# Gated linear recurrence in both directions: products shared by the two directions, and a head as one unit of the schedule

## What was changed

The levels 32, 16 and 8 are computed for both directions at once: keys and queries of the two directions stand in complementary halves of each block, one product gives both, and one mask (the old one or its transpose) takes both. The level of 64 (B0, B1) has keys and queries scaled for each direction, and one product after B1. The blocks of 8 (D0, D1) and the states (I0, I1) stay one for each direction. So a head has eight products. AT is set to zero by GpSimd, where a masked multiplication wrote it before. A head is one unit in the order. At its end stand the gates of both directions of the next head, the forward prefix sums before the copy of the output, and the backward prefix sums after the transposed y. The ring has seven buffers in place of five; the forget gates have one buffer for each direction, and no longer two that alternate by head.

```diff
-L64, INTER, L32, L16, L8, DK, DQ = range(7)
-ITEM_LEVEL = {L64: 64, L32: 32, L16: 16, L8: 8}
-ITEM_BUF = {L64: 2, INTER: 3, L32: 4, L16: 0, L8: 1, DQ: 2, DK: 3}
-
-USES = [(d, i) for d in range(2) for i in (L64, L32, INTER, L16, L8, DK)] + ["o", "yT"]
+D0, B0, I0, B1, I1, L32, L16, L8, D1 = range(9)
+NI = 9
+DIRECTION = {D0: 0, B0: 0, I0: 0, B1: 1, I1: 1, D1: 1}
+ITEM_LEVEL = {L32: 32, L16: 16, L8: 8}
+KEYS = {D0: 0, B0: 2, B1: 2, I0: 4, I1: 4, L32: 5, L16: 0, L8: 2, D1: 5}
+QUERIES = {D0: 1, B0: 3, B1: 3, L32: 6, L16: 1, L8: 3, D1: 6}
+SIG_BUF = {0: 4, 1: 0, "q": 1, "g": 0}
+CLAMP_BUF = {0: 4, 1: 6}
+NORM_BUF, Y_BUF = 6, 5
+NRING = 7
+
+USES = [D0, I0, B1, I1, L32, L16, L8, D1, "o", "yT"]
 NU = len(USES)
+MASK = {D0: 0, B1: 1, L32: 2, L16: 3, L8: 4, D1: 5}
 BANKS = [(0, 4), (4, 4), (8, 2)]
...
+    def head(h):
+        last = h == RH - 1
...
-        proj = lambda i: [((h, ("p", n - NP_STEPS)) if n >= NP_STEPS else (h + 1, ("p", n))) for n in ps[i] if n >= NP_STEPS or h + 1 < RH]
-        o = here(*([("z_last",)] if h == RH - 1 and d == 0 else [])) + here(("post", d, L64)) + proj(0) + here(("prod", d, L64), ("pre", d, L32), ("post", d, INTER), ("kt", d)) + proj(1)
-        o += here(("pre", d, L16), ("post", d, L32), ("fin", d, L64)) + proj(2)
-        o += here(("prod", d, L32), ("pre", d, L8), ("post", d, L16)) + following("sig")
-        o += here(("fin", d, L32)) + proj(3) + here(("prod", d, INTER), ("pre", d, DK), ("post", d, L8), ("pre", d, DQ))
-        o += here(("fin", d, INTER)) + following("fk") + proj(4) + here(("prod", d, L16), ("post", d, DK), ("post", d, DQ))
-        o += following("logf") + here(("fin", d, L16)) + proj(5) + here(("prod", d, L8))
-        o += here(("fin", d, L8)) + proj(6) + here(("prod", d, DK))
-        if d == 0:
-            return o + proj(8) + following("scan") + here(("fin", d, DK)) + following("etot") + proj(7) + [(nh, ("pre", nd, L64)), (nh, ("pre", nd, INTER))]
-        o += ([] if last else [(nh, ("q",))]) + here(("g",)) + ([] if last else [(nh, ("q_ln",))]) + here(("g_ln",), ("fin", d, DK))
-        o += [(h + 1, ("p", n)) for n in tail[0] if not last] + (halves[24:] if last else []) + here(("prod_o",))
-        o += following("scan", "etot") + ([] if last else [(nh, ("q_sig",))]) + here(("g_sig",), ("fin_o",)) + here(("gate",), ("norm",))
-        o += [(h + 1, ("p", n)) for n in tail[1] if not last]
-        o += ([] if last else [(nh, ("pre", nd, L64)), (nh, ("pre", nd, INTER))])
-        return o + here(("y",), ("prod_y",), ("fin_y",)) + [(h + 1, ("p", n)) for n in tail[2] if not last]
...
+        o += here(("prod", D0), ("pre", I0), ("post", B0), ("fin", D0)) + proj(2) + here(("g_clamp",), ("post", I0), ("kt", 0)) + proj(1)
+        o += here(("prod", I0), ("s_e", "g"), ("pre", B1), ("s_l", "g"), ("s_x", "g"), ("fin", I0), ("pre", I1)) + proj(4)
+        o += here(("post", B1), ("gate",), ("prod", B1), ("pre", L32), ("post", I1), ("fin", B1)) + proj(2) + here(("kt", 1)) + proj(1)
+        o += here(("prod", I1), ("post", L32), ("pre", L16), ("fin", I1)) + proj(2) + begun(6)
+        o += here(("prod", L32), ("post", L16), ("pre", L8), ("fin", L32)) + proj(2) + begun(8)
+        o += here(("prod", L16), ("post", L8), ("pre", D1), ("fin", L16)) + following(("clamp", 0), ("clamp", "q")) + proj(2) + begun(8)
+        o += following(("clamp", 1), ("s_e", 0), ("s_e", "q"), ("s_e", 1))
+        o += here(("prod", L8), ("post", D1)) + following(("s_l", 0), ("s_l", "q"), ("s_l", 1)) + here(("fin", L8)) + following(("s_x", 0)) + proj(3) + begun(6)
+        o += following(("s_x", "q"), ("s_x", 1), ("fk", 0)) + here(("prod", D1)) + following(("q_sig",), ("logf", 0)) + here(("fin", D1)) + following(("fk", 1)) + proj(1)
+        o += here(("prod_o",)) + following(("scan", 0), ("etot", 0), ("pre", D0), ("pre", B0), ("logf", 1)) + here(("fin_o",))
+        o += proj(2) + here(("norm",)) + following(("post", D0)) + here(("y",)) + proj(1) + here(("prod_y",), ("fin_y",)) + following(("scan", 1), ("etot", 1)) + proj(2)
...
-        ps0 = [[0], [1], [2], [3], [4], [5], [], [9, 10], [6, 7, 8]]
-        if h == 0:
-            ps0[0:2] = [[NP_STEPS + n for n in range(18, 21)], [NP_STEPS + n for n in range(21, NP_STEPS)] + [0, 1]]
-        o += unit(h, 0, ps0, None) + unit(h, 1, [[11], [12], [13], [14], [15], [16], []], [[17, 18, 19], [20, 21], [22, 23, 24]])
+        o += head(h)
...
                 elif kind == "fk":
-                    dve.wait_ge(f_exp, n2 + 1)
-                    steps.link(dve, TT(r4, r4, z, ALU.mult))
-
+                    d = tok[1]
+                    r, z = sig_buf(h, d), gates[:, d, :]
+                    dve.wait_ge(f_exp, 2 * h + d + 1)
+                    steps.link(dve, TT(r, r, z, ALU.mult))
                     TS(z, z, oml[:, d, h:h + 1], lb[:, d, h:h + 1], ALU.mult, ALU.add).then_inc(f_ready, 1)
+                    steps.link(dve, TS(kk[:, d, :], r, oml[:, d, h:h + 1], None, ALU.mult))
                 elif kind == "scan":
-                    if n2:
-                        dve.wait_ge(post, 7 * n2)
-                    steps.link(dve, TS(k, r4, oml[:, d, h:h + 1], None, ALU.mult))
-                    dve.wait_ge(log_f, n2 + 1)
-                    steps.link(dve, TS(r4, z, FLOOR, None, ALU.max))
-                    steps.give(nc.vector.tensor_tensor_scan(X[:, :], restart[:, :], z, 0.0, ALU.mult, ALU.add))
-                    steps.link(dve, nc.vector.tensor_tensor_scan(X8[:, :], restart[:, :], r4, 0.0, ALU.mult, ALU.add))
+                    d = tok[1]
+                    z, c8, x = gates[:, d, :], ring[:, CLAMP_BUF[d], :], X[:, d, :]
+                    dve.wait_ge(log_f, 2 * h + d + 1)
+                    steps.link(dve, TS(c8, z, FLOOR, None, ALU.max))
+                    steps.give(nc.vector.tensor_tensor_scan(x, restart[:, :], z, 0.0, ALU.mult, ALU.add))
+                    steps.link(dve, nc.vector.tensor_tensor_scan(X8[:, :], restart[:, :], c8, 0.0, ALU.mult, ALU.add))
...
+                    if item in (D0, D1):
+                        d = DIRECTION[item]
+                        rq = ring[:, QUERIES[item], :]
+                        if item == D1:
+                            full(dve, h, L32)
                         b8 = X8[:, :].rearrange("p (b h) -> p b h", h=8)
-                        m = 3 + d
-                        ref = wide(b8[:, :, m:m + 1], 8)
-                        rb = r.rearrange("p (b h) -> p b h", h=8)
-                        TT(rb, b8, ref, ALU.subtract).then_inc(pre, 2)
+                        TT(rq.rearrange("p (b h) -> p b h", h=8), b8, wide(b8[:, :, 3 + d:4 + d], 8), ALU.subtract).then_inc(pre, 1)
+                    elif item in ITEM_LEVEL:
+                        hh = ITEM_LEVEL[item]
+                        for d in range(2):
+                            xb = blocks(X[:, d, :], hh)
+                            ref = wide(reference(X[:, d, :], d, hh), hh)
+                            TT(blocks(rk, hh)[:, :, d, :], xb[:, :, d, :], ref, ALU.subtract)
+                            last = TT(blocks(rq, hh)[:, :, qhalf(d), :], xb[:, :, qhalf(d), :], ref, ALU.subtract)
+                        last.then_inc(pre, 1)
...
+                if h:
+                    full(pool, h - 1, "o")
+                nc.gpsimd.memset(AT[:, :, :], 0.0).then_inc(at_zero, 1)
...
-                        elif d == 1 and i == DK:
+                        mask = maskb[:, MASK[item]:MASK[item] + 1, :].broadcast_to([P, nt, P])
+                        if item == D1:
                             if b:
-                                dve.wait_ge(g_free, 3 * use(h, (d, i)) + b)
-                            steps.link(dve, TT(dtmp[:, 0:nt, :], src, maskf[:, 1:2, :].broadcast_to([P, nt, P]), ALU.mult))
+                                dve.wait_ge(g_free, 3 * use(h, item) + b)
+                            steps.link(dve, nc.vector.copy_predicated(dtmp[:, 0:nt, :], mask, src))
                             last = TT(at, at, dtmp[:, 0:nt, :], ALU.add)
                         else:
-                            j = {(0, L32): 0, (0, L16): 1, (0, L8): 2, (0, DK): 3, (1, L64): 4, (1, L32): 5, (1, L16): 6, (1, L8): 7}[(d, i)]
-                            last = nc.vector.copy_predicated(at, maskb[:, j:j + 1, :].broadcast_to([P, nt, P]), src)
+                            last = nc.vector.copy_predicated(at, mask, src)
```

More of the change, by code:

```diff
@@ L2090, in rec_order @@
[L2090 to L2093, removed]
+        following = lambda *toks: [] if last else [(h + 1, t) for t in toks]
+        steps = iter(range(NP_STEPS))
+        proj = lambda n: [] if last else [(h + 1, ("p", next(steps))) for _ in range(n)]
@@ new lines, in head @@
+        halves = iter([(n, c, k) for n, c in ((0, 0), (0, 1), (1, 0), (1, 1)) for k in range(RH - 1)])
+        begun = lambda n: here(*[("w", *next(halves)) for _ in range(n)]) if last else []
+        o = here(("z_last",)) if last else []
```

(85 more changed lines are left out.)

337 lines of the change are left out of this document (134 added, 203 removed).

## The program it belongs to

```python
        k_fw, lf_fw = gates(zf_fw, lower_bounds[r, 0])
        k_bw, lf_bw = gates(zf_bw, lower_bounds[r, 1])
        o_fw, s_fw = gla_chunk_scan(q, k_fw, v, lf_fw, s0_fw)
        o_bw, s_bw = gla_chunk_scan(flip(q), flip(k_bw), flip(v), flip(lf_bw), s0_bw)
        o = o_fw + flip(o_bw)
...
    def step(S, inp):          # gla_chunk_scan, for each chunk
        b = jnp.cumsum(gc, axis=2)
        inter = jnp.einsum('bhtd,bhde->bhte', qc * jnp.exp(b), S)
        scores = jnp.einsum('bhtd,bhsd,bhtsd->bhts', qc, kc, jnp.exp(rel))
        intra = jnp.einsum('bhts,bhse->bhte', scores, vc)
        S_new = jnp.exp(b_last)[..., None] * S + jnp.einsum(
            'bhsd,bhse->bhde', kc * jnp.exp(b_last[:, :, None, :] - b), vc)
```

## The kernel as it stood

| what | before |
| --- | --- |
| time, median of 3 runs | 4147.64 us (4145.16 to 4153.25) |
| span of the profiled execution | 4147.0 us |
| PE busy in the whole span | 3888.1 us (94%) |
| DVE busy in the whole span | 1740.8 us (42%) |
| ACT busy in the whole span | 1139.7 us (27%) |
| first product of the recurrence starts at | 2073.0 us |
| first and last transpose of y start at | 2204.0 and 3082.2 us |
| granted TensorE clock, 2050 to 2975 us | 1.00 |

### Its profile

How to read it: one execution, slowest core, us unless ns; L and a number is a source line. 1 busy time by engine, 2 the same in 40 slices (tenths; PEclk the granted TensorE clock), 3 DMA queues, 4 the chain that set the end, 5 groups by cost and what they waited for, 6 DMA issues and landing times. The chain is left out here.

```text
span 4147.0 us, 56349 instructions
## 1 busy us (share of the span) xinstructions
PE 3888.1 (94%) x24035; PEld 3136.3 (76%) x24035; DVE 1740.8 (42%) x2860; ACT 1139.7 (27%) x2164; POOL 201.2 (5%) x237
## 2 busy tenths in 40 slices
PE   7999989999799999999899999999879699999998
PEld 3444456654599999997788888888854599999997
DVE  3325457745411111111468788888875411111112
ACT  4010135533211011110444555445534211011112
POOL 1010000000000000000000000000000000000000
PEclk9999989999899999999899999999989899999999
DMA  5432010023888888887210100100223688888886
GB/s 191 142 124 76 16 51 1 1 88 112 279 266 260 258 257 258 252 257 246 67 29 29 30 29 17 35 29 25 81 86 116 208 267 260 258 255 259 254 254 237
DMA packets 507896, 617.88 MB, mean 149 GB/s; under 512 B 17282, under 2 KB 467508, under 8 KB 501632
## 3 DMA queue, kind: packets, MB, share of 16 engines
q1 hardware_dynamic: 482400, 518.89, 38.6%
q0 software_dynamic: 21984, 84.77, 7.3%
q10 hardware_dynamic: 3264, 10.63, 0.6%
HBM read 561.08 MB, written 53.15 MB: 148 GB/s over the span
## 5 line engine op out<-in xcount | busy, mean ns | idle before, releaser
L1866 PEld LDWEIGHTS moe_pgu<-step_hnT,expert_w 128*128 128x128 f32 x8192 | 1115.3, 190 | 20.3 <-issue 20.3
L1866 PE MATMUL moe_pgu<-step_hnT,expert_w 128*128 128x160 f32 x8192 | 1123.4, 300 | 7.1 <-DVE moe_hT L2013 4.0
L2013 DVE TENSOR_TENSOR moe_hT<-moe_sg,moe_pgu 128x160 f32<-128x160 f32 x256 | 81.9, 321 | 970.4 <-PE moe_pgu L1866 960.3
L1878 PE MATMUL moe_pol<-expert_w,moe_hT 128*128 128x256 f32 x2048 | 457.5, 381 | 2.4 <-DVE moe_hT L2013 1.0
L1934 ACT ACTIVATE moe_sg<-moe_pgu 128x160 f32<-128x160 f32 x256 | 77.5, 303 | 1307.4 <-PE moe_pgu L1866 1295.6
L2217 PE MATMUL l_psm<-step_hnT,rec_w 128*128 128x256 f32 x1920 | 425.7, 380 | 3.5 <-ACT l_zc L2300 1.9
L1878 PEld LDWEIGHTS moe_pol<-expert_w,moe_hT 128*128 128x128 f32 x2048 | 383.2, 190 | 59.0 <-DVE moe_hT L2013 9.9
L2217 PEld LDWEIGHTS l_psm<-step_hnT,rec_w 128*128 128x128 f32 x1920 | 362.1, 191 | 51.6 <-ACT l_zc L2300 2.3
L2221 PE MATMUL l_psm<-rec_w,step_hnT 128*128 128x256 f32 x1280 | 282.4, 379 | 0.0
L2221 PEld LDWEIGHTS l_psm<-rec_w,step_hnT 128*128 128x128 f32 x1280 | 240.4, 190 | 31.3
L2025 DVE SCALAR_TENSOR_TENSOR moe_ol<-moe_pol,step_gates,moe_gate_f 128x512 f32<-128x512 f32 x64 | 48.0, 750 | 434.6 <-PE moe_pol L1878 434.6
(11 more groups left out here) (445 smaller groups left out, 4436.4 us busy)
## 6 DMA issues: line engine op xcount, KB each, us to landing
expert_w<-in_moe_w_gu SPq DMA_DIRECT2D x256, 1024.0 KB, 10.5
expert_w<-in_moe_w_down SPq DMA_DIRECT2D x128, 1024.0 KB, 13.4
late_w<-in_mod_w POOLq DMA_DIRECT2D x24, 1024.0 KB, 5.2
rec_w<-in_r_w_in SPq DMA_DIRECT2D x40, 512.0 KB, 4.0
scratch_xm<-op_x ACTq DMA_DIRECT2D x20, 512.0 KB, 2.6
scratch_xn<-op_xn POOLq DMA_DIRECT2D x20, 512.0 KB, 5.4
mod_w<-in_mod_w SPq DMA_DIRECT2D x8, 1024.0 KB, 16.5
op_mod<-in_mod_w SPq DMA_DIRECT2D x8, 1024.0 KB, 8.4
```

The costliest lines, as they stand in the source:

```text
L1866: m = nc.tensor.matmul(pgu[2 * (f % 2) + part][:, :], w[j][:, k, (f % 2) * P:(f % 2 + 1) * P], ring[:, k, e % 8, :], start=(k == 0), stop= ...
L1878: m = nc.tensor.matmul(pol[q // 2][:, (q % 2) * SW:(q % 2 + 1) * SW], hT[:, k, 0:CL], w[8 + q][:, k, :], start=(k == 0), stop=(k == KD - 1))
L2013: nc.vector.tensor_tensor(hT[:, f, :], sg[:, f % 2, :], pgu[2 * (f % 2) + 1][:, :], ALU.mult).then_inc(multiplied, 1)
```

## Measured

Slower: a run takes 1.2% more time than it did.

The changed kernel takes 4195.3 us (median of 4, 4194.2 to 4199.4) against 4146.9 us before (median of 4, run beside it). The ratio is 1.0117, 95% interval 1.0102 to 1.0131: slower by 48.4 us. The forecast was 4171 us, slower; the way was right, and the loss is twice what was forecast.

The account below looks back on a forecast made before the run. TensorE was taken to bound the recurrence. Some 15 us of new waiting against 9.6 saved loses 37 us over seven heads; the last head wins about 10; sum +25 us, forecast 4171 us, range 4125 to 4203.

Parts of the forecast that it names:

- TensorE sets the pace: In the recurrence TensorE bounds the time: 96 of 100 us busy at a granted clock of 1.00, with VectorE at 82%.
- four of twelve products a head are worth 9.6 us: Four 10-tile products a head go, 2.4 us each: 9.6 us a head, 77 us over eight, if TensorE stays fed.
- The way to y: Head's end, last product to transpose of y: y at about 32 us, TensorE's work about 21 us, a wait of 11.
- The backward sums cost another 7 us: Backward scans and reversals (13 us) precede the first state product's keys: TensorE has 18 us against about 25.
- Some 15 us of new waiting: TensorE's new waits at the head's end and before the first state product, against 9.6 us saved a head.
- +5: Net loss of about 5 us a head: some 15 us of new waiting against 9.6 us saved.
- The last head wins about 10 us: In the last head, where VectorE's chain already sets the pace: about 10 us won, four times a 2.4 us product.
- the sum: Whole kernel: the loss over seven heads and the last head's gain come to +25 us.
- 37 over seven: Loss of 37 us over the seven heads that have projections to fill with, about 5 us a head.

## Review

### Why the prediction was right in its direction and wrong in its size

The kernel became 48.4 us slower where about 24 us were forecast. The main cause: the new order puts more VectorE and ScalarE work at a head's end than TensorE has work to cover, so TensorE waits in two places in every head, before the transpose of y (4.5 and 2.5 us) and at the next head's start (6.5 us), and runs slowly after each wait. With the same arithmetic and only the order changed (backward prefix sums in the next head, where VectorE is idle; two pieces of the next head's work after y instead of before it; ScalarE's exponential of the backward totals and those for the backward keys after projection copies) the kernel took 4097.5 us, against 4195.3 us for the change and 4146.7 us before.

**TensorE sets the pace, and four of twelve products a head are worth 9.6 us: right.** Doing the four shared products twice in the changed kernel raised the time by 64.4 us, 8.1 us a head. It is not the full 9.6 because 2.3 us less went to instructions at the lower clock, while 0.7 us more went to waiting.

**The way to y, the normalised and gated output, is about 32 us against 21 us of work for TensorE, a wait of 11 us: right as a chain.** From the end of the last product (2309.0 us) to the transpose (2339.6) are 30.6 us. TensorE's wait in it was 4.5 + 2.5 = 7.0 us, and the projection step between the two took 6.55 us in place of about 3.6. With the projection copies put ahead of ScalarE's other work it showed as one wait of 11.9 us, of which about 1.8 were made by that edit. With the next head's first scaling and the backward logarithm put behind y the kernel took 4175.6 us; the one is VectorE's and the other ScalarE's, so how much of the way each of them holds up is not separated. The rival reading, that ScalarE's order alone holds TensorE up, fell: with the copies freed the kernel took 4206.8 us, and TensorE waited for VectorE instead, 11.9 us for y and 5.8 us for the first state keys.

**The backward sums cost another 7 us: right in size, 6.5 us, through another wait.** I had TensorE wait for the keys of the first state product. It waited for a projection copy, behind a ScalarE exponential that waits for the totals of the same sums (the totals at 2357.2 us, the copy at 2357.6). These keys were ready only at 2365.7, so with the copy out of the way TensorE waits for them, up to 5.8 us in the run with the copies put ahead. The difference matters when one repairs it: moving the sums and the exponential of their totals into the next head gave 4197.1 us, no gain, since that exponential went with them and held the copies again; moving them, with that exponential behind the fourth projection step after the first state product and two copies put ahead of the exponentials for the backward keys, gave 4138.4 us.

**Some 15 us of new waiting: too much; and a term was missing, the clock.** Over six whole heads the idle time of TensorE rose from 3.9 to 13.9 us a head: 10.0 us, not 15. But its busy time fell only from 124.5 to 122.7 us, 1.8 us and not 9.6. The other 7.8 us are, but for 0.4 us, instructions at the lower clock: the granted clock fell from 1.00 to 0.94 over the heads, and after each wait instructions were slow: a projection step 6.55 us in place of 3.62, the transposes 2.35 in place of 1.31, the two steps after them 7.74 in place of 7.07, two more behind the second wait 9.79 in place of 7.07. These make 7.4 us. The ledger of a head is -9.6 + 10.0 + 7.8 = +8.2 us, and the starts of the transposes show 136.5 - 128.4 = 8.1, the same but for rounding. I had +5. The two errors are in part one: a slow step before y fills time that I had counted as waiting. The slowness that is not so covered is at least about 2.2 us a head: with useless products in the waits the clock stayed at 1.00, y came as late after the last product as in the changed kernel (33.0 us), and the kernel took 4183.8 us, 11.5 us less. The Trainium skill, TensorE: Matmul & The Clock Gate, section HAM oscillation, describes a tensor engine that falls back to the lower clock in every round of a loop in which it waits for a DMA; this trace agrees for waits of another kind, with a granted clock of 0.56 in the step behind the wait of 4.5 us, 0.84 in the 10 us from the transpose on and 1.00 in the middle of the head.

**The last head wins about 10 us: wrong, 1.5 us.** That term was four products of TensorE, in a head in which, by the forecast itself, VectorE sets the pace. Its 106.1 us became 104.6. The products do count there in part: with the four done twice the last head took 111.3 us, 6.6 us more. So the new order costs it about 5 us, an estimate: 6.6 less the 1.5 that were won. TensorE stands 13.7 us there before the first state keys (3048.1 us), with no projection to do, because the backward sums are in front of them. But that wait is hardly what eats the gain: with the sums moved and ScalarE's order mended the last head still takes 103.8 us, and 103.7 us with the way to y shortened too. VectorE's work in the last head did not grow either, its busy time fell from 91.0 to 77.1 us. Which waits ate the gain was not tried and stays open.

The step that failed is thus the sum, in the size of two of its terms. The cost of a head's end was set at 15 us of waiting, with nothing for the clock, where 10.0 us of waiting and 7.8 us of slow instructions were measured: +8.1 us a head in place of +5, 48.8 us over six heads in place of 37 over seven. And the last head was set at -10 us, where it was -1.5. The first head hardly counts: its transpose starts at 2203.2 us, against 2204.0.

The forecast's arithmetic adds to it a little. A wait of 11 us where it was 1.4, and 7 more, make 16.6 us and not 15; one comes to 15 only by taking off the two waits of 1.0 us a head for block totals that the kernel before had (L2434) and the changed one lost, and they are not named. And 37 less 10 is 27, where 25 was written and 23 forecast.

### What to carry to other kernels

Before merging work of a full engine, count for each section of the schedule what the other engines must finish there and what that engine has to do meanwhile; a saving of 9.6 us a round is lost to a section or two in which the full engine stands idle for 10 us, and the clock that falls there takes more. In a list that orders all engines at once, a small operation that waits late (here 0.2 us of ScalarE) holds every buffer copy behind it, so a chain is moved together with all that waits for it. And a single move that gives nothing is no proof against its theory until the trace shows which wait took over.

### What the runs showed of the hardware that was not expected

TensorE fell to the lower clock after gaps of 4.5 and 6.5 us (granted clock 0.56 in the step behind the first and 0.73 in the two steps behind the second), and useless products in the same gaps kept it at 1.00 and made the kernel 11.5 us faster. In the forecast the clock had no term. The length of one gap alone doesn't tell what follows: behind a wait of 3.0 us the transposes of y took 1.31 us with only the way to y shortened, and 2.39 us in some heads of the run with the sums moved too.

A change of ScalarE's function table took 1.28 us and nothing more that shows: at 2298.53 us a logarithm of 1.27 us, at 2299.82 the load, at 2301.12 an exponential (ScalarE of the changed kernel, columns as above).

```profile
2298.53 1.27 ACT L2352 ACTIVATE rec_gates<-rec_ring 128x1280 f32<-128x1280 f32 x1
2299.82 1.28 ACT L2357 ACT_TABLE_LOAD   x1
2301.12 1.27 ACT L2357 ACTIVATE rec_gates<-rec_gates 128x1280 f32<-128x1280 f32 x1
```

The Trainium skill, ScalarE: Activation LUTs, section What ACT_TABLE_LOAD costs, gives about 1.28 us for the load and about 1.38 us more to drain; the second part is not in this trace, and the measurement decides here.
